# Fox attention's softmax denominators: partition_all_reduce on GpSimd in place of a TensorE product with ones, and another order of GpSimd's work

### Which function is being tuned?

```python
def causal_block_attention(q, k, v, log_cum=None):
    ...
    def one_block(i):
        ...
        s = jnp.einsum('bqhd,bkhd->bhqk', qi, k, preferred_element_type=jnp.float32) * scale
        if lc_t is not None:
            ci = lax.dynamic_slice_in_dim(lc_t, start, QBLOCK, axis=2)
            s = s + ci[..., :, None] - lc_t[..., None, :]
        qpos = start + jnp.arange(QBLOCK)
        mask = kpos[None, :] <= qpos[:, None]
        s = jnp.where(mask, s, -jnp.inf)
        p = jax.nn.softmax(s, axis=-1)
        return jnp.einsum('bhqk,bkhd->bqhd', p.astype(v.dtype), v)

def fox_layer(x, g_in, w_in, b_f, w_out):
    ...
    q, k, v, f_logit, gate = split_cols(z, ODD_SPLITS)
    log_f = jax.nn.log_sigmoid(f_logit.astype(jnp.float32) + b_f.astype(jnp.float32))
    log_cum = jnp.cumsum(log_f, axis=1)
    o = causal_block_attention(...)
    return x + (o.reshape(B, S, FOX_WIDTH) * jax.nn.silu(gate)) @ w_out
```

### Which lines change?

For steps 0 to 13 TensorE's product with ones is gone, and with it its place in the ring of PSUM banks; steps 14 and 15 keep it. GpSimd does `partition_all_reduce` with `add` on `SU[0]` into `RC` and on `SU[1]` into `ML[1]`; ScalarE copies the upper 64 partitions of `ML[1]` into `RC` (`act_fox_join`), and VectorE takes the reciprocal of `RC` in place. `pool_left(u + 1)` moves from ahead of the maxima of step `u` to behind them, and the maximum of the second head waits for ScalarE's copy.

```diff
--- before.py
+++ after.py
@@ -1614,6 +1614,7 @@
         st_moved, st_exp, st_sum, st_pv, st_out = (e.again() for e in (pt_v, sw_exp, sw_out, pv_done, og_done))
         vt_turned, vt_a = q_turned.again(), qt_a.again()
         gates_done = sw_gr.again()
+        sums_spread, sums_joined = event("fox_sums_spread"), event("fox_sums_joined")
 
         FOX_STEPS = 16
         fox_kind, fox_place = {}, {}
@@ -1651,7 +1652,8 @@
             if u >= 1:
                 fox_order[("o", u - 1)] = len(fox_order)
                 fox_order[("d", u - 1)] = len(fox_order)
-                fox_ring(("d", u - 1), "v")
+                if u == 15:
+                    fox_ring(("d", 14), "v")
         fox_order[("o", 15)] = 6
         fox_keys = list(fox_order)
 
@@ -1674,8 +1676,11 @@
         def fox_free(key):
 
             n = fox_order[key]
-            if n >= 4:
-                fox_emptied(P, fox_keys[n - 4])
+            n -= 4
+            while n >= 0 and fox_keys[n][0] == "d" and fox_keys[n][1] < 14:
+                n -= 4
+            if n >= 0:
+                fox_emptied(P, fox_keys[n])
             return fox_bank(key)
 
         QUADS = 15
@@ -1952,7 +1957,8 @@
                         pe_quad(u, 1, 1, 2)
                 if u:
                     pe_fox_values(u - 1)
-                    pe_fox_sums(u - 1, fox_free(("d", u - 1)))
+                if u == 15:
+                    pe_fox_sums(14, fox_free(("d", 14)))
                 if quad:
                     for j in range(2, 7):
                         pe_quad(u, j)
@@ -2001,6 +2007,11 @@
                 C.wait_ge(st_moved, fox_chunks_before(u, h) + i + 1)
                 w = sx(g, h, b, lo, n)
                 act.activation(w, w, ACT.Exp).then_inc(st_exp.sem, 1)
+
+        def act_fox_join(u):
+
+            C.wait_ge(sums_spread, 2 * u + 2)
+            act.activation(RC[64:128, :], ML[1][64:128, :], ACT.Copy).then_inc(sums_joined.sem, 1)
 
         def act_fox_spread(u, h):
 
@@ -2032,6 +2043,8 @@
                     act.activation(VF[:, 0:4, :], tiled(bank(4), 4), ACT.Copy).then_inc(vt_a.sem, 1)
                     C.wait_ge(vt_turned, u + 1)
                     act.activation(VF[:, 4:8, :], tiled(bank(5), 4), ACT.Copy).then_inc(vt_a.sem, 1)
+                if 1 <= u <= 14:
+                    act_fox_join(u - 1)
                 for h in range(2):
                     act_fox_spread(u, h)
                 act_fox_exp(u, 0)
@@ -2109,11 +2122,15 @@
         def dve_fox_out(u):
 
             p, g = u // 2, u % 2
-            if u < 15:
+            if u < 14:
+                V.wait_ge(sums_joined, u + 1)
+                vs(vec.reciprocal(RC, RC))
+                if u % 2 == 0 and u + 1 < QUADS:
+                    dve_quad(u + 1, 2)
+                vs.done()
+            elif u == 14:
                 fox_made(V, ("d", u))
                 vec.reciprocal(RC, fox_bank(("d", u))).then_inc(ring_v.sem, 1)
-                if u % 2 == 0 and u + 1 < QUADS:
-                    dve_quad(u + 1, 2)
                 fox_emptied(V, ("d", u))
             else:
                 V.wait_ge(last_sums, 1)
@@ -2186,18 +2203,22 @@
             pool_right()
             for u in range(FOX_STEPS):
                 g = u % 2
-                if u + 1 < QUADS:
-                    pool_left(u + 1)
                 for h in range(2):
                     G.wait_ge(kmax_done, 2 * u + h + 1)
                     if u:
                         G.wait_ge(m_spread, 2 * u + h - 1)
+                    if h:
+                        G.wait_ge(sums_joined, min(u, 14))
                     pool.partition_all_reduce(ML[h], MR[h], 128, bass.bass_isa.ReduceOp.max).then_inc(m_known.sem, 1)
+                if u + 1 < QUADS:
+                    pool_left(u + 1)
                 for h in range(2):
                     for i, (b, n, lo) in enumerate(fox_chunks(u)):
                         G.wait_ge(st_exp, fox_chunks_before(u, h) + i + 1)
-                        if i == 0 and u:
-                            fox_made(G, ("d", u - 1))
+                        if i == 0 and u == 15:
+                            fox_made(G, ("d", 14))
+                        elif i == 0 and u:
+                            G.wait_ge(sums_spread, 2 * u + h - 1)
                         for c in range(b, b + n):
                             s, su = sx(g, h, c, lo)[:, 0, :], SU[h][:, lo:512]
                             if c == 0:
@@ -2211,6 +2232,15 @@
                                 gs(m)
                             else:
                                 m.then_inc(st_sum.sem, 1)
+                if u < 14:
+                    for h in range(2):
+                        G.wait_ge(st_sum, 2 * u + h + 1)
+                        if h == 0:
+                            G.wait_ge(st_out, u)
+                        else:
+                            G.wait_ge(m_spread, 2 * u + 2)
+                        pool.partition_all_reduce((RC, ML[1])[h], SU[h], 128, bass.bass_isa.ReduceOp.add
+                                                  ).then_inc(sums_spread.sem, 1)
 
         out2 = PairStep(True, w_o2, [scr(0, 2048), scr(8, 2048), scr(24, 2048)],
                         [[scr(34 + 2 * j, 512) for j in range(3)], [scr(20, 512), scr(22, 512), scr(32, 512)]],
```

### What does the profiler show before the change?

The page is one execution under the profiler, slowest core; times in us unless marked ns, Lnnn a source line. Parts: engine busy times, 40 slices in busy tenths (PEclk is TensorE's granted clock), DMA queues, the critical chain, the costliest instruction groups (busy, mean ns, idle before and its releaser), DMA issues.

```text
span 2344.6 us, 25543 instructions
## 1 busy us (share of the span) xinstructions
PE 2250.1 (96%) x9297; PEld 1287.0 (55%) x9297; DVE 1438.3 (61%) x2951; ACT 583.6 (25%) x1339; POOL 730.2 (31%) x565
## 2 busy tenths in 40 slices
PE   8899999999999999999999999999999999969995
PEld 4677656764444444444444566774465464448784
DVE  4544424556667888877868546667541144678877
ACT  2344433331223223323231211112110031100105
POOL 1000000016555565565456000001752105522225
PEclk9999999999999999999999999999999999979998
DMA  7000210032011011011025410110343022378986
GB/s 243 1 1 1 90 37 1 1 110 81 36 36 36 19 36 36 19 36 36 18 91 171 113 36 14 45 36 33 138 156 140 0 72 75 126 266 265 309 256 267
DMA packets 134972, 204.34 MB, mean 87 GB/s; under 512 B 17480, under 2 KB 75720, under 8 KB 134840
## 3 DMA queue, kind: packets, MB, share of 16 engines
q1 hardware_dynamic: 127208, 183.61, 23.2%
q0 software_dynamic: 6768, 18.80, 3.1%
q10 hardware_dynamic: 864, 0.22, 0.0%
HBM read 172.26 MB, written 36.19 MB: 89 GB/s over the span
## 4 chain that ended last, share of the span: by engine, by line
PE 68%; DVE 13%; POOL 8%; issue 7%; ACT 2%; DMA 2%; SPq 0%; POOLq 0%; DVEq 0%; ACTq 0%
PE banks L172 64%; PE banks L175 4%; POOL arena L2209 3%; DVE arena L3904 2%; DVE arena L2106 2%; DVE arena L2058 1%; DMA arena<-x_scratch 1%; DVE arena L2074 1%; POOL arena L1488 1%; DVE arena L2114 1%; POOL arena L1489 0%; POOL arena L1483 0%; POOL arena L1506 0%; POOL arena L1491 0%; DVE arena L931 0%
## 5 line engine op out<-in xcount | busy, mean ns | idle before, releaser
L172 PE MATMUL banks<-arena 128*128 128x512 f32 (+13 forms) x8203 | 2148.1, 451 | 55.4 <-DVE arena L483 10.7
L172 PEld LDWEIGHTS banks<-arena 128*128 128x128 f32 (+4 forms) x8203 | 1175.3, 182 | 966.9 <-issue 861.6
L260 POOL TENSOR_TENSOR arena<-arena 128x1 f32<-128x1 f32 (+1 forms) x93 | 78.8, 847 | 447.3 <-DVE arena L2745 311.8
L2209 POOL TENSOR_TENSOR arena<-arena 128x512 f32<-128x512 f32 (+3 forms) x160 | 167.2, 1047 | 130.9 <-issue 76.1
L1483 POOL TENSOR_TENSOR arena<-arena 128x512 f32<-128x512 f32 x4 | 9.3, 2323 | 572.5 <-PE banks L175 453.4
L175 PE MATMUL banks<-arena 128*128 128x128 f32 (+1 forms) x1000 | 146.3, 278 | 19.3 <-DMA arena<-x_scratch,slots 6.5
L175 PEld LDWEIGHTS banks<-arena 128*128 128x128 f32 (+1 forms) x1000 | 114.8, 141 | 58.5 <-issue 45.8
L2074 DVE TENSOR_TENSOR arena<-arena 128x512 f32<-128x512 f32 (+3 forms) x160 | 128.3, 863 | 23.6 <-ACT arena L1995 23.6
L3904 DVE STREAM_TRANSPOSE arena<-arena 32x256 f32<-32x256 f32 x304 | 132.4, 436 | 4.0
L2106 DVE TENSOR_TENSOR arena<-arena,banks 128x512 f32<-128x512 f32 (+4 forms) x160 | 89.6, 624 | 24.0 <-ACT banks L2013 24.0
L2195 POOL PARTITION_ALL_REDUCE arena<-arena x32 | 59.6, 1903 | 98.6 <-issue 89.0
(11 more groups left out here) (351 smaller groups left out, 1836.3 us busy)
## 6 DMA issues: line engine op xcount, KB each, us to landing
arena<-in_w_gate_up_dram SPq DMA_DIRECT2D x17, 2048.0 KB, 11.3
x_scratch<-arena SPq DMA_DIRECT2D x40, 512.0 KB, 2.9
arena<-in_w_down_dram SPq DMA_DIRECT2D x17, 1024.0 KB, 12.7
arena<-in_o_w_in_dram SPq DMA_DIRECT2D x32, 512.0 KB, 5.4
arena<-x_scratch SPq DMA_DIRECT2D x32, 512.0 KB, 6.0
arena<-in_x_dram SPq DMA_DIRECT2D x16, 512.0 KB, 7.2
arena<-in_w_in_dram SPq DMA_DIRECT2D x16, 512.0 KB, 7.2
arena<-in_w_xkv_dram SPq DMA_DIRECT2D x4, 2048.0 KB, 10.4
```

The source lines that it names most:

```text
L172: return pe.matmul(o, a, b, start=start, stop=stop)
L260: return pool.tensor_tensor(y, v, mhalf[:, 0:v.shape[1]], ALU.pow)
L2209: m = pool.tensor_tensor(su, sx(g, h, 0, 0)[:, 0, :] if g and c == 1 else su, s, ADD)
```

### What were the times without the change?

| | before |
|---|---|
| median of 3 runs | 2349.74 us (2349.5 to 2350.55) |
| the profiled execution's own time | 2345.9 us |
| its span | 2344.6 us |
| TensorE busy in the span | 2250.1 us (96%) |
| VectorE busy | 1438.3 us (61%) |
| GpSimd busy | 730.2 us (31%) |
| ScalarE busy | 583.6 us (25%) |
| chain that ended last: PE, DVE, POOL, issue | 68%, 13%, 8%, 7% |

### What happened to the run time?

Run time went up by 3.3%.

| | before | after |
|---|---|---|
| median | 2349.62 us (2349.1 to 2350.55, 4 runs) | 2429.06 us (2425.56 to 2430.43, 4 runs) |
| the profiled execution's span | 2344.6 us | 2427.1 us |
| TensorE busy | 2250.1 us | 2254.5 us |
| GpSimd busy | 730.2 us | 801.3 us |
| mean granted clock of TensorE | 0.99 | 0.97 |

The changed kernel is slower, by a ratio of 1.0331 (95% interval 1.0318 to 1.0345), which is 79.4 us.

A forecast was written before the change was run, and what follows sets the result against it. TensorE and GpSimd's closed loop were taken to bound the Fox stage together. 2349.7 us, plus 40 for seven longer GpSimd pairs, plus 2.5 for late maxima, made 2392 us, range 2370 to 2420.

The forecast's parts named there:

- GpSimd runs a closed loop that bounds the stage: Fox stage: GpSimd, busy only 315 us, repeats every 70.4 us per pair of steps, with TensorE bounding the stage beside it.
- Two stretches of each a pair: GpSimd idles at "issue" about 5.8 us ahead of each pair of all-reduces, 6.8 us ahead of the first sum behind.
- An add all-reduce priced like a maximum: GpSimd's two added all-reduces a step were to take 1.8 to 1.95 us each, four per pair 7.5 us.
- the forecast's 5.7 us of growth: Lengthening of GpSimd's pair of steps, from 70.4 to about 76.1 us.
- the 76.1 forecast: Predicted length in us of a pair of steps on GpSimd, 70.4 before; over seven pairs +40 us.
- the forecast's sum: Whole-kernel time: 2349.7 + 40 + 2.5 = 2392 us.
- The new waits priced at 2 to 3 us: VectorE waits for the sums ahead of reciprocal and quad evictions; late next maxima add 2 or 3 us.
- TensorE's stalls of "some microseconds": TensorE was to stall some microseconds in each even step, because VectorE waits for the sums ahead of the quad's evictions.
- TensorE's 12 us of relief worth nothing: Removing the product with ones in 14 of 16 steps saves TensorE 12 us, but gains no time.
- `pool_left` behind the maxima hides 1.25 us of waiting and perhaps half a microsecond more: Moving the quad sums behind the maxima hides GpSimd's 1.25 us wait for ScalarE and perhaps half a microsecond more.
- The way to the other side: GpSimd's "issue" idle time shrinks under more work; TensorE alone bounds the stage, gaining 12 us: 2338 us; chance of faster 0.08.

### Why was the prediction wrong in size and right in direction?

The main cause of the 79.4 us is the time that the 28 new add all-reduces occupy GpSimd, at 3.3 us each: put into the kernel alone, with no engine waiting for them and TensorE's product still there, they and the new order took 2417.1 us against 2346.9, 70.3 us. The order alone gains 8.4 us, so the all-reduces alone take 78.6. They last 91.7 us in all; part of that fell into slack that the order had left to GpSimd. In the changed kernel the chain of work that ended last has nothing on it from 880 to 1110 us but GpSimd and its changes of work.

- GpSimd runs a closed loop that bounds the stage, with changes of work that it cannot hide: right. A pair of steps went from 70.4 to 82.8 us with nearly the same idle times, 5.8 us ahead of the all-reduces and about 7 us ahead of the first ordinary instruction behind them. Two stretches of each a pair were forecast, and there are two. The Trainium skill, GPSIMD Engine Reference, section Instruction dispatch, gives about 6 us (5.95 measured) from `MODIFY_POOL_CONFIG` to the first instruction of freshly loaded code; here it is 5.5 us (945.24 to 950.78 in the kernel before), close to it, and it recurs at each change back to the all-reduces. The 7 us on the way back to ordinary work the page doesn't state.
- An add all-reduce priced like a maximum, 1.8 to 1.95 us, four of them 7.5 us a pair: this is the step that failed. It lasts 3.30 us on the mean of 28, four take 13.0 us a pair, and the forecast's 5.7 us of growth became 12.4. The same instruction set to max in the same place lasted 1.87 us. With add set to max where nobody waits, the pair was 75.7 us (76.3 on the mean of seven) against the 76.1 forecast: the loop was understood and this one price in it wrong. With 13.0 us in place of 7.5 the forecast's sum would have been 2392 + 7 x 5.5 = 2430 us, against 2429.1 measured. That it comes so near is partly luck. The loop alone cost 70.3 us where this sum has 78.5, and the new waits cost 9.1 where it has 2.5. By the Trainium skill, Perfetto Trace Analysis, section GPSIMD Engine Instruction, GpSimd's spans are better read from start to start; by that, two adds take 6.39 us (982.10 to 988.49) and two maxima 3.50 us (995.32 to 998.82 where nobody waits for them and both are maxima), so 1.45 us apart each, and 28 x 1.45 = 40 us, against 37.5 us measured between those two kernels.
- The new waits priced at 2 to 3 us: too low. The changed kernel lies 9.1 us above the one where nobody waits for the sums (79.4 against 70.3, which is at the edge of the noise), though by the forecast's estimate TensorE has 12 us less to do in it. With max in place of add the same difference is 20.0 us (52.8 against 32.8), well clear of it. VectorE waits for the sum ahead of the quad's evictions, TensorE idles 10.7 to 12.4 us in an even step, works 2.8 to 5.6 us at half clock after it, and the next maxima reach GpSimd late, by 2.06 us a pair with add and up to 4.81 with max. It is a second loop just behind the first. The slower GpSimd is, the more of this second loop is hidden in these runs. Which of the new waits makes it was not tested one by one.
- TensorE's stalls of "some microseconds": they were forecast and are real, 83.6 us in all at one eviction, nearly the size of the loss. But they are mostly the symptom: where VectorE waits for nothing new, this stall is absent and a loss of 70.3 us stands.
- TensorE's 12 us of relief worth nothing: in keeping with the outcome, since TensorE stands idle instead. It was not measured by itself.
- `pool_left` behind the maxima hides 1.25 us of waiting and perhaps half a microsecond more in each pair: right in the changed kernel, where this wait is gone, ordinary work became 2.1 us a pair shorter and the gaps ahead of it 1.2 us longer. Alone, this order gave 2338.5 us against 2346.9, but three quarters of that gain is one that the sum did not have: the first maxima come 6.0 us earlier (6.6 in the changed kernel), once. The pairs themselves take 70.1 us on the mean in place of 70.3, because TensorE, busy 449 of 450 us, then sets them.
- The way to the other side, that "issue" is slack which shrinks when GpSimd has more to do: out. The idle time ahead of the all-reduces was 11.78 us a pair before and 11.64 after.

### What carries over to other kernels?

Price an instruction on GpSimd by its operation as well as its name and size: an all-reduce with add cost 1.8 times one with max. Before work is moved to an engine because it is idle two thirds of the time, follow its idle time through one period of the loop. Here nearly all of it ended at "issue" and not at another engine, and it was not slack: 40 us of difference in GpSimd's work showed as 37.5 us of difference in the time. An idle stretch that ends at another engine is not all slack either, where a change of work lies inside it. Of a change in two parts, measure each alone: here the reordering was a gain of 8 us, most of it made once at the start of the stage, buried under the 79 us of the other part.

### What did the runs show of the hardware that was not expected?

In the changed kernel the granted clock of TensorE fell to half during idle stretches of 10.7 to 12.4 us and was full again 2.8 to 5.6 us after work resumed, in seven pairs of steps.

GpSimd's all-reduces hold up VectorE where both operands of VectorE's instruction lie in SBUF. In the changed kernel two maxima of VectorE (L2087, 128x512) that normally take 1.28 us together take up to 3.31 when they start in the first add all-reduce. Its evictions of the scores in the same stretch (L2071), one of whose operands lies in PSUM (`banks`), are not held: four of them take 1.38 us in both cases below, 0.47 or 0.34 us each as in the kernel before.

```profile
687.98 6.49 POOL L2242 PARTITION_ALL_REDUCE arena<-arena  x2 [6.04 <-issue]
688.05 3.31 DVE L2087 TENSOR_TENSOR arena<-arena 128x512 f32<-128x512 f32 x2
691.28 1.38 DVE L2071 SCALAR_TENSOR_TENSOR arena<-banks,arena 128x256 f32<-128x256 f32 x4
...
769.89 6.49 POOL L2242 PARTITION_ALL_REDUCE arena<-arena  x2 [5.81 <-issue]
771.29 1.98 DVE L2087 TENSOR_TENSOR arena<-arena 128x512 f32<-128x512 f32 x2
...
1016.96 6.60 POOL L2242 PARTITION_ALL_REDUCE arena<-arena  x2 [5.84 <-issue]
1019.19 1.28 DVE L2087 TENSOR_TENSOR arena<-arena 128x512 f32<-128x512 f32 x2
1020.39 1.38 DVE L2071 SCALAR_TENSOR_TENSOR arena<-banks,arena 128x256 f32<-128x256 f32 x4
```

Taken one by one, the first of the two maxima starts 0.07 to 1.92 us behind the all-reduce in five of the seven odd steps, and ends 2.78 or 2.79 us behind it in all five; the second runs its usual 0.68 us. So the first is held, though not to the end of the all-reduce at 3.25 us. In the two other steps it starts later, 2.23 and 2.56 us behind. Then it is not held, and the next all-reduce is longer instead, 3.44 and 3.77 us against 3.32. With max in place of add, held maxima end 1.59 or 1.67 us behind the start.

In the second all-reduce of the pair one more maximum is held, so the last maxima end at a fixed distance behind it. That is why GpSimd's wait for them is 2.06 us in every odd step, however the engines stood before. The Trainium skill, GPSIMD Engine Reference, section Specifications, says that GpSimd's way to SBUF is shared with VectorE and that VectorE's instructions with two SBUF inputs contend for it; these rows agree. No run here changed the operands of one instruction to show it.
